# Sample-group value products of a two-layer decoder step: blocks by key block, two batches interleaved page by page

## Chip, cores and metric

The kernel runs on one NeuronCore of a Trainium2 chip. The metric is the device time of one execution in microseconds (us). Engines go by short names: PE is TensorE's matmul stream and PEld its weight loads, DVE is VectorE, ACT is ScalarE, POOL is GpSimd, SP is SyncE. SP and POOL also issue the DMAs that matter here.

## What is computed

One inference step of a 2-layer decoder over 256 prompt tokens and a sample group of 8 batches with 4 new tokens each. The part that the change touches is the sample group's sparse attention over a paged cache of 2048 past keys (16 pages of 128 keys per batch):

```python
k_sel = jnp.where(sel, ck[layer, phys].astype(k.dtype), gather(k, nidx))
v_sel = jnp.where(sel, cv[layer, phys].astype(v.dtype), gather(v, nidx))

def sparse_attend(q, k_sel, v_sel, valid):
    B, Tq = q.shape[:2]
    qg = q.reshape(B, Tq, C_KV_HEADS, C_HEADS // C_KV_HEADS, HEAD_DIM)
    s = jnp.einsum('bqgrd,bqkgd->bqgrk', qg, k_sel).astype(jnp.float32) * (HEAD_DIM ** -0.5)
    s = jnp.where(valid[:, :, None, None, :], s, -jnp.inf)
    p = jax.nn.softmax(s, axis=-1).astype(v_sel.dtype)
    o = jnp.einsum('bqgrk,bqkgd->bqgrd', p, v_sel)
    return o.reshape(B, Tq, C_DIM)
```

The kernel doesn't gather the selected keys. It reads all pages of keys and of values, and a mask brings the weights of keys that were not selected to zero.

## The kernel before

Each engine has a program of its own, and semaphores order them. The eight batches are two groups (`grp`) of four (`b4`). A *block* is four pages of one batch, 512 keys: 512 KB of keys or of values in float32. There are four key blocks (`kb`) per batch, so a layer reads 64 blocks: 32 of keys, then 32 of values. All go through `kvring`, a ring of four slots in SBUF.

**Loading.** `kv_blocks` (L365) walks over the 64 blocks on two queues. SP issues pages 0 and 1 of each block and POOL pages 2 and 3, each page a 128 KB DMA with a page number read from a table first. From the fifth block on, each queue first waits for `kvblock_free`, which PE raises when it has read the block that lay in this slot. For values the order was batch by batch: `kb, b4 = i % 4, i // 4`, so four blocks in a row belong to one batch.

**Keys.** The scores of a block are two float32 products with a stationary operand of 32 columns (the batch's 32 rows of queries), written to the 32 PSUM partitions of that batch. Neighbouring blocks are of different batches, so they use different 32-column strips of the array. The profile shows each float32 product as two records.

**Values.** When the masked softmax of a group is ready (`sample_exp`), PE transposes it (L476) and ACT copies it to SBUF as `ptg` (L1240, `sample_probsT`). Then come the products of the group, 64 over 16 blocks: for batch `b4`, for block `kb`, for page `p`, one product of 128 keys x 32 rows of weights (stationary) with 128 keys x 256 value columns (moving), accumulated in the 32 partitions of the batch. All 16 products of a batch are in one strip of the array. A short product with the batch's own new tokens (32 rows, `vtok`) closes each batch. `mark("kvblock_free")` hangs the release of a block on its last product. After both groups ACT and DVE take the result, PE transposes it, and DVE prepares the recurrent branch; PE has only short stretches of work in the time that follows.

`block_in` (L700) makes PE wait until both queues' DMAs for the slot have landed; the slot number is `nblk % 4`. A DMA here is 128 KB, and `in_v` is the cache of values in HBM, `in_k` that of keys, `arena` the SBUF region in which the ring lies, `bank` a PSUM bank.

Of the kernel before, what the change touches and what calls it, by code (L numbers as in the profile page):

```python
# [168 lines left out]
def build(nc, io, marks, found):  # L169
    ctx = ExitStack()  # L170
    with ctx:
# [103 lines left out]
        kvring = Carve(kv_at)(4, 1024)  # L275
# [89 lines left out]
        def kv_blocks(eng, ln, who, mine, L, lo, hi):  # L365

            for n in range(lo, hi):
                name, grp, i = "kv"[n // 32], n // 16 % 2, n % 16
                kb, b4 = (i // 4, i % 4) if name == "k" else (i % 4, i // 4)
                if n >= 4:  # L370
                    eng.wait_ge(*ln.after("kvblock_free"))
                for p in mine:
                    at = page(who, 4 * grp + b4, 4 * kb + p) + L * NPHYS
                    if name == "k":
                        dst = kvring[:, n % 4, :].rearrange("p (g k) -> p g k", g=2)[:, :, PAGE * p:PAGE * (p + 1)]
                        src = io["k"][bass.ds(at, 1)].rearrange("a p (g k) -> (a p) g k", g=2)
                    else:
                        dst, src = kvring[:, n % 4, 256 * p:256 * (p + 1)], one(io["v"][bass.ds(at, 1)])
                    eng.dma_start(dst, src).then_inc(*ln.up(f"{who}_kvblock_in{n % 4}", 16))  # L379
# [80 lines left out]
        def _(eng):  # L460
# [11 lines left out]
            def mm(out, lhsT, rhs, start=True, stop=True):  # L472
                state["last"] = nc.tensor.matmul(out, lhsT, rhs, start=start, stop=stop, skip_group_check=True)  # L473
# [9 lines left out]
            def mark(name):  # L483

                if state["last"] is not None:
                    state["last"].then_inc(*pe.up("pe_step"))
                    state["last"] = None
                pe.mark(name)
# [72 lines left out]
            def body(L):  # L561
# [135 lines left out]
                def block_in():  # L697

                    slot = nblk % 4
                    eng.wait_ge(*pe.next(f"sp_kvblock_in{slot}", 32))  # L700
                    eng.wait_ge(*pe.next(f"pool_kvblock_in{slot}", 32))
                    return slot
# [28 lines left out]
                for grp in range(2):  # L731
                    eng.wait_ge(*pe.after("sample_exp"))
                    for j in range(0, 17, 4):
                        ps = use("A")
                        for i in range(j, min(j + 4, 17)):
                            n = P if i < 16 else NSM
                            tr(ps[0:n, P * (i - j):P * (i - j + 1)], scg[grp][:, P * i:P * i + n])
                        last().then_inc(*pe.up("bankA_full"))
                    eng.wait_ge(*pe.after("sample_probsT"))
                    ps = use("V")  # L740
                    for b4 in range(4):
                        rows, to = slice(32 * b4, 32 * b4 + 32), ps[32 * b4:32 * b4 + 32, 0:256]
                        for kb in range(4):
                            vblk_ = kvring[:, block_in(), :]
                            for p in range(4):
                                mm(to, ptg[grp][:, 4 * kb + p, rows], vblk_[:, 256 * p:256 * p + 256],
                                   kb == 0 and p == 0, False)
                            nblk += 1
                            mark("kvblock_free")
                        mm(to, ptg[grp][0:NSM, 16, rows], vtok[0:NSM, 2, :], False, True)  # L750
                    last().then_inc(*pe.up("bankV_full"))
                for grp in range(2):
# [1321 lines left out]
```

## Time and profile before

| | us |
|---|---|
| median of 3 runs | 2787.44 (2785.91 to 2789.9) |
| the profiled execution, its own time | 2783.58 |
| its span, first to last instruction | 2781.9 |
| value products of layer 0, two groups, first to last PE record | 648.8 to 716.9 |
| the same of layer 1 | 2031.2 to 2098.6 |

The profile is of one execution. A stretch of the span is read engine by engine: who is busy, and what ended the waits of who is not. PE is busy for 84% of the span, but in the value stretches "busy" says little by itself, since records of neighbouring products overlap; the times at which records begin, and the times at which DMAs are issued, say more.

### The profile page before, as it was taken

How to read it: one execution, taken by the hardware profiler on the slowest of the kernel's cores; microseconds unless marked ns; L12 is line 12 of the kernel's file. 1: busy time of each engine (PE TensorE's matmuls, PEld its weight loads, DVE VectorE, ACT ScalarE, POOL GpSimd, SP SyncE). 2: the span in 40 equal slices, each digit the busy share in tenths (PEclk: the TensorE clock that was granted, in tenths of full speed). 3: DMA queues.
4: the chain of work that ended last, by engine and by line, in shares of the span. 5: the costliest groups of instructions: out<-in, count | busy, mean ns of one | idle time of the engine just before them, and what ended most of it. 6: DMA issues, size and time to landing. Idle time of an engine off the chain costs nothing. (4 is left out here: it accounts for less than half of the span.)

```text
span 2781.9 us, 37052 instructions
## 1 busy us (share of the span) xinstructions
PE 2346.6 (84%) x14712; PEld 1905.7 (69%) x14712; DVE 1390.9 (50%) x1908; ACT 746.5 (27%) x1017; POOL 242.0 (9%) x414
## 2 busy tenths in 40 slices
PE   5999999659669598899879999896594795988997
PEld 5998761414258498899879977523142694978997
DVE  4552131893554655554555522328936526555545
ACT  3332120201121233333433311202011212433333
POOL 1000004243100000000000000042330000000000
PEclk9999995888788599999999999868786986999999
DMA  5444332464200044344445433234551000443453
GB/s 199 171 170 145 125 116 66 129 177 145 69 1 16 17 167 156 132 167 169 166 144 179 167 136 123 104 92 127 146 180 33 1 17 33 182 162 126 167 174 117
DMA packets 119534, 341.78 MB, mean 123 GB/s; under 512 B 18145, under 2 KB 75618, under 8 KB 88002
## 3 DMA queue, kind: packets, MB, share of 16 engines
q1 hardware_dynamic: 98482, 292.56, 30.5%
q0 software_dynamic: 17312, 41.78, 5.0%
q10 hardware_dynamic: 3568, 5.07, 0.5%
q8 instruction: 117, 1.92, 0.3%
q14 instruction: 55, 0.45, 0.0%
HBM read 334.28 MB, written 5.07 MB: 122 GB/s over the span
## 5 line engine op out<-in xcount | busy, mean ns | idle before, releaser
L473 PE MATMUL bank<-arena_r 128*128 128x288 f32 x3648 | 945.5, 296 | 126.7 <-DVE h_r L1423 52.3
L473 PE MATMUL bank<-arena_r,ring_r 128*128 128x288 f32 x2944 | 875.9, 298 | 0.0
L473 PEld LDWEIGHTS bank<-arena_r 128*128 128x128 f32 x3648 | 655.3, 191 | 130.6 <-DVE h_r L1423 54.9
L473 PE MATMUL bank<-arena 128*128 128x128 f32 (+13 forms) x3256 | 599.2, 382 | 75.6 <-DMA arena<-in_k 25.9
L473 PE MATMUL bank<-h_r,arena_r 128*128 128x288 f32 x1920 | 573.1, 298 | 0.0
L473 PEld LDWEIGHTS bank<-arena_r,ring_r 128*128 128x128 f32 x2944 | 561.9, 191 | 0.0
L473 PEld LDWEIGHTS bank<-arena 128*32 128x32 f32 (+8 forms) x3256 | 306.7, 167 | 361.5 <-issue 167.9
L1418 DVE TENSOR_TENSOR ring_r<-ring,arena_r 128x2048 fp32r<-128x2048 f32 x200 | 451.7, 2288 | 189.1 <-ACT arena_r L1089 166.9
L1089 ACT ACTIVATE arena_r<-ring 128x2048 fp32r<-128x2048 f32 x200 | 379.8, 1912 | 458.0 <-PE bank L473 457.0
L473 PEld LDWEIGHTS bank<-h_r,arena_r 128*128 128x128 f32 x1920 | 367.7, 192 | 0.0
L473 PE MATMUL bank<-h,ring 128*128 128x288 f32 (+2 forms) x1280 | 319.9, 411 | 13.3 <-DVE h L1433 13.3
L473 PEld LDWEIGHTS bank<-h,ring 128*128 128x128 f32 (+2 forms) x1280 | 240.2, 189 | 89.9 <-DVE h L1433 14.2
L1448 DVE TENSOR_TENSOR arena<-bank,arena 128x288 f32<-128x288 f32 x88 | 40.3, 458 | 271.8 <-PE bank L473 271.8
L363 POOL DMA_DIRECT2D arena<-in_ki x128 | 66.9, 522 | 846.4 <-PE bank L473 799.9
L473 PE MATMUL bank<-arena,cst 128*128 128x288 f32 (+3 forms) x100 | 50.1, 664 | 82.1 <-DVE arena L1605 51.6
L476 PE MATMUL bank<-cst,arena 128*128 128x128 f32 (+1 forms) x230 | 46.6, 356 | 72.3 <-DVEq L335 38.3
L379 POOL DMA_DIRECT2D arena<-in_k x128 | 90.7, 709 | 154.1 <-PE bank L473 103.7
L473 PEld LDWEIGHTS bank<-arena,cst 128*128 128x128 f32 (+2 forms) x100 | 25.2, 265 | 105.9 <-DVE arena L1605 51.8
L1480 DVE TENSOR_SCALAR tmp<-bank 128x288 f32<-128x288 f32 (+1 forms) x14 | 6.2, 457 | 177.2 <-PE bank L473 177.1
L476 PEld LDWEIGHTS bank<-cst,arena 128*128 128x128 f32 (+1 forms) x230 | 35.8, 180 | 80.6 <-DVEq L335 40.0
L473 PE MATMUL bank<-tmp,cst 128*128 128x288 f32 (+1 forms) x188 | 57.3, 459 | 39.8 <-ACT tmp L1095 30.5
L1110 ACT ACTIVATE arena<-bank 128x288 f32<-128x288 f32 x88 | 36.3, 413 | 188.1 <-PE bank L473 188.1
(262 smaller groups left out, 1746.0 us busy)
## 6 DMA issues: line engine op xcount, KB each, us to landing
ring<-in_w SPq DMA_DIRECT2D x240, 1024.0 KB, 4.9
arena<-in_k SPq DMA_DIRECT2D x128, 128.0 KB, 3.6
arena<-in_k POOLq DMA_DIRECT2D x128, 128.0 KB, 3.4
arena<-in_v SPq DMA_DIRECT2D x128, 128.0 KB, 3.2
arena<-in_v POOLq DMA_DIRECT2D x128, 128.0 KB, 3.2
arena<-in_ki POOLq DMA_DIRECT2D x128, 32.0 KB, 2.0
arena<-in_ki SPq DMA_DIRECT2D x128, 32.0 KB, 2.0
arena<-in_s POOLq DMA_DIRECT2D x2, 1024.0 KB, 5.1
```

The costliest lines, as they stand in the source:

```text
L363: eng.dma_start(kiring[0:HD, n % 4, PAGE * p:PAGE * (p + 1)], one(io["ki"][bass.ds(at, 1)])).then_inc(*ln.up(f"{who}_kiblock_in{n % 4}", 16))
L379: eng.dma_start(dst, src).then_inc(*ln.up(f"{who}_kvblock_in{n % 4}", 16))
L473: state["last"] = nc.tensor.matmul(out, lhsT, rhs, start=start, stop=stop, skip_group_check=True)
L476: state["last"] = nc.tensor.transpose(out, in_, C("ident")[0:in_.shape[0], 0:in_.shape[0]])
L1089: a(as_r(slab_r[:, m_ % ROUNDED, :]), ring[:, SPLIT[m_] % SLOTS, :], ACT.Copy).then_inc(*ac.up("act_step"))
L1110: a(hid[:, j, :], ps[:, 0:T], ACT.Silu).then_inc(*ac.up("bankA_free"))
L1418: tt(as_r(w_), w_, as_r(slab_r[:, m_ % ROUNDED, :]).bitcast(F32), ALU.subtract).then_inc(*ve.up("dve_step"))
L1448: tt(hid[:, j, :], take()[:, 0:T], hid[:, j, :], ALU.mult).then_inc(*ve.up("bankV_free"))
L1480: ts(sq[0:m, 4 + i, :], take()[0:m, 0:T], 1.0 / HD, EPS, ALU.mult, ALU.add).then_inc(*ve.up("bankV_free"))
```

## The change

Values are walked through in the order that keys already have, key block by key block with the four batches inside. PE takes two blocks at once, of batches 0 and 1, then of batches 2 and 3: it waits for both, and goes page by page with one product of the one batch and one of the other. Both blocks are released behind the last product of the pair. The closing products of the four batches come together at the group's end. The count of products and of DMAs is unchanged, and so is the size of each.

```diff
-                kb, b4 = (i // 4, i % 4) if name == "k" else (i % 4, i // 4)
+                kb, b4 = i // 4, i % 4
@@ in the tensor program
-                    for b4 in range(4):
-                        rows, to = slice(32 * b4, 32 * b4 + 32), ps[32 * b4:32 * b4 + 32, 0:256]
-                        for kb in range(4):
-                            vblk_ = kvring[:, block_in(), :]
+                    quads = [(slice(32 * b4, 32 * b4 + 32), ps[32 * b4:32 * b4 + 32, 0:256]) for b4 in range(4)]
+                    for kb in range(4):
+                        for pair in (quads[0:2], quads[2:4]):
+                            pages_ = []
+                            for _ in pair:
+                                pages_.append(kvring[:, block_in(), :])
+                                nblk += 1
                             for p in range(4):
-                                mm(to, ptg[grp][:, 4 * kb + p, rows], vblk_[:, 256 * p:256 * p + 256],
-                                   kb == 0 and p == 0, False)
-                            nblk += 1
+                                for (rows, to), vblk_ in zip(pair, pages_):
+                                    mm(to, ptg[grp][:, 4 * kb + p, rows], vblk_[:, 256 * p:256 * p + 256],
+                                       kb == 0 and p == 0, False)
                             mark("kvblock_free")
+                            mark("kvblock_free")
+                    for rows, to in quads:
                         mm(to, ptg[grp][0:NSM, 16, rows], vtok[0:NSM, 2, :], False, True)
```

TensorE's program before, where the value products of a layer's first group begin. `bank4` is the group's PSUM bank, `sp_kvblock_in0` and `pool_kvblock_in0` are the two queues' semaphores of ring slot 0:

```order
L473 MATMUL bank4<-arena 32x256 [waits sp_kvblock_in0,pool_kvblock_in0,bankV_free,bankA_free]
L473 MATMUL bank4<-arena 32x256 x3
L473 MATMUL bank4<-arena 32x256 [waits pool_kvblock_in1,sp_kvblock_in1]
L473 MATMUL bank4<-arena 32x256 x3
L473 MATMUL bank4<-arena 32x256 [waits pool_kvblock_in2,sp_kvblock_in2]
L473 MATMUL bank4<-arena 32x256 x3
L473 MATMUL bank4<-arena 32x256 [waits pool_kvblock_in3,sp_kvblock_in3]
L473 MATMUL bank4<-arena 32x256 x4
```

The same place in the changed kernel:

```order
L473 MATMUL bank4<-arena 32x256 [waits pool_kvblock_in0,sp_kvblock_in1,sp_kvblock_in0,pool_kvblock_in1,bankV_free,bankA_free]
L473 MATMUL bank4<-arena 32x256 x7
L473 MATMUL bank4<-arena 32x256 [waits sp_kvblock_in3,pool_kvblock_in3,pool_kvblock_in2,sp_kvblock_in2]
L473 MATMUL bank4<-arena 32x256 x7
L473 MATMUL bank4<-arena 32x256 [waits sp_kvblock_in1,pool_kvblock_in1,pool_kvblock_in0,sp_kvblock_in0]
```

Before, a wait for one slot stood ahead of every four products. Now a wait for two slots stands ahead of every eight, in which the two batches alternate. The programs of SP and POOL have the same instructions in the same places; only the page that each of their value DMAs fetches is another.

## Rows read from the trace of the kernel before

**Rows 1.** Instructions in order of time, PE, layer 0's values: start, length, what, idle before.
```profile
648.76 29.00 PE L473 MATMUL bank<-arena 128*32 128x256 f32 x118 [1.19 <-ACT arena L1240]
678.08 4.16 PE L473 MATMUL bank<-arena 128*32 128x256 f32 x18 [0.32 <-DMA arena<-in_v]
682.16 2.08 PE L476 MATMUL bank<-cst,tmp 128*128 128x128 f32 x17
685.44 11.42 PE L473 MATMUL bank<-arena 128*32 128x256 f32 x50 [1.20 <-ACT arena L1240]
697.52 19.47 PE L473 MATMUL bank<-arena 128*32 128x256 f32 x86 [0.67 <-DMA arena<-in_v]
716.93 0.44 PE L476 MATMUL bank<-cst,arena 128*128 128x128 f32 x2
```

**Rows 2.** Stretches of layer 0: groups one and two and what lies around.
```profile
core 0: us, PE busy (x) PEld busy (x) DVE busy (x) ACT busy (x) POOL busy (x), PEclk, DMA share, GB/s
648.70:682.20 33.50, 33.08 (x137) 14.81 (x137) 10.51 (x38) 0.01 (x1) 15.96 (x30) 0.93 0.74 221
...
685.40:717.00 31.60, 30.84 (x137) 14.01 (x138) 0.00 (x0) 0.00 (x0) 12.90 (x24) 1.00 0.67 205
717.00:790.00 73.00, 27.59 (x68) 15.73 (x69) 58.15 (x97) 14.88 (x23) 1.20 (x2) 0.56 0.01 2
```

**Rows 3.** Layer 1's values in order of time: PE, its first and last rows.
```profile
2031.24 28.96 PE L473 MATMUL bank<-arena 128*32 128x256 f32 x118 [1.19 <-ACT arena L1240]
...
2098.60 0.44 PE L476 MATMUL bank<-cst,arena 128*128 128x128 f32 x2
```

**Rows 4.** Stretches, PE alone: busy, granted clock, DMA share, GB/s.
```profile
534.00:536.00 2.00, 1.93 (x17) 1.00 0.45 90
536.00:541.00 5.00, 0.00 (x0) 1.00 0.90 323
541.00:544.40 3.40, 3.04 (x6) 0.50 0.81 250
544.40:600.00 55.60, 47.35 (x136) 1.00 0.86 251
648.76:653.60 4.84, 4.84 (x12) 0.50 0.00 0
653.70:716.90 63.20, 60.92 (x278) 1.00 0.77 233
```

**Rows 5.** A stretch of layer 0's values without a pause, PE alone.
```profile
666.60:673.30 6.70, 6.70 (x33) 1.00 0.88 265
```

**Rows 6.** Key products of layer 0 in order of time, PE.
```profile
533.99 1.94 PE L473 MATMUL bank<-arena 128*32 128x512 f32 x16
...
551.77 1.88 PE L473 MATMUL bank<-arena 128*32 128x512 f32 x4 [0.43 <-DMA arena<-in_k]
...
557.16 3.35 PE L473 MATMUL bank<-arena 128*32 128x512 f32 x8 [1.45 <-DMA arena<-in_k]
```

**Rows 7.** POOL's value DMAs of layer 0 in order of time, after each group's start.
```profile
653.34 0.54 POOL L379 DMA_DIRECT2D arena<-in_v  x1 [50.02 <-PE bank L473]
654.24 0.54 POOL L379 DMA_DIRECT2D arena<-in_v  x1 [0.36 <-issue]
...
688.32 0.54 POOL L379 DMA_DIRECT2D arena<-in_v  x1 [4.15 <-PE bank L473]
689.22 0.54 POOL L379 DMA_DIRECT2D arena<-in_v  x1 [0.36 <-PE bank L473]
690.12 0.54 POOL L379 DMA_DIRECT2D arena<-in_v  x1 [0.37 <-issue]
691.02 0.54 POOL L379 DMA_DIRECT2D arena<-in_v  x1 [0.36 <-PE bank L473]
...
693.12 0.54 POOL L379 DMA_DIRECT2D arena<-in_v  x1 [0.36 <-issue]
```

**Rows 8.** The same in layer 1, the first one.
```profile
2035.84 0.54 POOL L379 DMA_DIRECT2D arena<-in_v  x1 [50.10 <-PE bank L473]
```

**Rows 9.** POOL's fourth DMA after a pause, by tile: issued at 656.65, 691.02, 2039.10, 2073.24.
```profile
DMA to landing us min/median/max: 2.9/2.9/2.9
...
DMA to landing us min/median/max: 3.8/3.8/3.8
...
DMA to landing us min/median/max: 3.0/3.0/3.0
...
DMA to landing us min/median/max: 3.2/3.2/3.2
```

**Rows 10.** By tile: all layer 0 value DMAs from 650 on, then POOL's of 693.12.
```profile
DMA to landing us min/median/max: 1.9/3.1/4.3
...
DMA to landing us min/median/max: 4.3/4.3/4.3
```

**Rows 11.** PEld in order of time: blocks in one strip, a closing product, the next batch.
```profile
664.15 1.44 PEld L473 LDWEIGHTS bank<-arena 128*32 128x32 f32 x8 [0.49 <-issue]
666.00 0.13 PEld L473 LDWEIGHTS bank<-arena 32*32 32x32 f32 x2 [0.41 <-issue]
666.54 1.43 PEld L473 LDWEIGHTS bank<-arena 128*32 128x32 f32 x8 [0.41 <-issue]
```

**Rows 12.** SP's value DMAs of layer 0 in order of time, from group two's start.
```profile
687.82 8.71 SPq L379 DMA_DIRECT2D arena<-in_v  x10
```

## The prediction, made before the changed kernel ran

> **What bounds the kernel now.** I read the stretches first, since the share over the whole span mixes stages. In layer 0's value stretches [rows 2] PE is busy for 33.1 of 33.5 us and for 30.8 of 31.6 us, ACT does nothing, DVE has 10.5 us of unrelated work in the first and none in the second. In the 73 us behind them DVE is busy for 58 us: it waited for the values. So a microsecond gained or lost in these stretches is one of the whole kernel, in both layers. They last from 648.76 to 716.93 and from 2031.24 to 2098.60 [rows 1, 3], 135.5 us of 2783.6.
>
> What bounds the stretches is read from starts, not from busy time. A pause-free piece has 33 records in 6.70 us with two cut at its edges [rows 5], so a record begins each 0.216 us or so (6.70/31) at the granted clock 1.0 (2.4 GHz). A block is 8 records, 1.73 us of PE. POOL issues its DMAs 0.90 us apart when it has no wait [rows 7], two per block, so 1.80 us per block. PE waited for values twice in layer 0, for 0.32 and 0.67 us [rows 1]. PE at 1.73, POOL at 1.80, DMA engines at a share of 0.74 over the first group: the stage is nearly balanced. Taking time off PE alone can't give much, and what matters is the turn of the ring.
>
> **Part one: do neighbours overlap?** At 533.99 four key blocks lay ready, and their 16 records of 512 columns took 1.94 us [rows 6]. With one block at hand, four such records take 1.88 us (551.77). So four blocks of four strips ran in the time of one, side by side. Value records in one strip follow each other. Now two strips alternate: 16 records of a pair in 8 steps of 0.216, 1.73 us where two blocks took 3.46.
>
> Here a rule of the Trainium skill speaks against the full factor of two. Its page "TensorE: Matmul & The Clock Gate", section "Part 3: Packing small matmuls — row/col tiling", says that products start and end strictly in program order. A float32 product is two records, so the second record of the one batch would hold back the first of the other, and a pair would take nine steps, not eight. The row of 1.94 us stands against it here, for by such an order four blocks of four records would have needed 13 steps of 0.43.
>
> **Part two: the turn of the ring.** This is the term that decides. Before, every slot was freed by its own block: four stages in flight. Now the ring is two slots of two blocks. A pair's refill can't be issued before the whole pair is multiplied, and the pair can't be started before both blocks have landed. One round of such a pair, all from the rows of before:
>
> 1. From PE's first record to POOL's first refill: group two began at 685.44, and POOL, which was waiting, issued at 688.32 [rows 1, 7]: 2.88 us for 8 steps, the last record's end, the wait and the page number. A pair has 8 steps too: 2.88.
> 2. POOL's three further DMAs, since it has four per pair now: 3 x 0.90 = 2.70 (688.32 to 691.02).
> 3. The fourth one's way: 2.9, 3.8, 3.0, 3.2 us in the four places of before where a fourth DMA follows a pause [rows 9], mean 3.2. The median of all is 3.1, the ends 1.9 and 4.3 [rows 10].
> 4. From landing to PE's first record: DMA of 693.12 with 4.3 gives 697.4, PE went on at 697.52 [rows 1, 7, 10]: 0.1.
>
> Sum 2.88 + 2.70 + 3.2 + 0.1 = 8.9 us for a round, in which two pairs pass, four blocks: 2.22 us per block. POOL's own pace would be 7.2 us per round, so POOL stands still for 1.7 us of each. Before, a block's round was 2.88 + 0.90 + 3.2 + 0.1 = 7.1 us for four slots, 1.77 us per block, about POOL's pace: it just fitted.
>
> Layer 0: POOL's first refill is at 653.34 as before, as the first pair takes the 8 slow steps that the first block took. The pairs 0, 2, 4 ... 14 hang on each other. Pair 14's refill begins six rounds later, at 653.34 + 53.4 = 706.7, its last page lands 5.9 later at 712.6. Pair 15's four POOL DMAs are 3.6 behind (4 x 0.90): 716.2. Then 0.1, 8 steps with the last record's end 1.9 (2.88 less about 1.0 of waiting and page number on POOL), and the closing products. These drain the strips once: from the last weight load of a block to the next batch's it was 666.54 - (664.15 + 1.44) = 0.95 with one closing product between [rows 11], of which some 0.6 is beyond the normal step. All four together: 0.6, an estimate from these three rows. 716.2 + 0.1 + 1.9 + 0.6 = 718.8. The middle adds about 0.5: group one ends near 683.2, 1.0 later than before, the 3.28 us of transposes and ACT's copy [rows 1] bring PE to 686.5, when pair 8 has been there for 0.5 us. End 719.3 against 716.93: +2.4. Layer 1: everything is 1382.5 later (2035.84 - 653.34) [rows 8], so 2101.8 against 2098.60: +3.2. Together +5.6 us. The gains are inside this: PE's 27 us of steps saved per layer (16 pairs x 1.73) and three of four closing drains per group (3 x 0.6) only turn into waiting for `in_v`.
>
> **Part three: the clock.** PE worked without a pause; now it works 1.7 us and stands for some 1.9 and 3.5 us in turn (the pairs of a round are 3.6 and 5.3 apart). In the trace the clock stayed at 2.4 GHz through pauses of up to 1.45 us [rows 4, 6], and it fell to 1.2 GHz after the 5.4 us pause at 536 to 541.4 [rows 4]. A pause of 3.5 lies between. A pair at 1.2 GHz takes 8 x 0.43 instead of 8 x 0.216, +1.7 us (0.43 from 12 records in 4.84 us at 648.76, with one cut [rows 4]). On the other side, the first pair of a layer packs more work into the slow start, and the clock may rise earlier than at 653.6: 0 to -1.7 per layer. I take one slow pair per layer, +1.7, less 1.2 for the rise and for slow pairs that fall outside the chain: +0.5 per layer, +1 in all. The Trainium skill's page named above tells in its section "HAM oscillation — how this bites in real kernels" of a kernel whose clock fell at each wait for DMA between bursts, the same danger; no row here has pauses of this length in series.
>
> Everything else costs nothing: the DMAs have the same sizes and count, and the register loads on SP and POOL are the same. SP starts half a microsecond ahead of POOL (687.82 against 688.32) and ten of its DMAs take 8.71 us, the same pace as POOL's [rows 7, 12], so it lands ahead. Work behind the values starts later by what the stretch loses; DVE and ACT have no slack there.
>
> Sum: 2783.58 + 5.6 + 1 = about 2790 for a run like the profiled one. That run lies 3.9 under the median, so against the median: 2787.44 + 6.6 = **2794**.
>
> **Rivals.** A. *POOL's pace.* If the ring never held POOL back, 55 more DMAs of 0.90 after 653.34 end at 703; with 3.2 + 0.1 + 1.9 + 0.6 and a microsecond for the middle the end is near 710, 7 us earlier per layer: 2774. It needs a way of 1.5 us for the fourth DMA (7.2 - 2.88 - 2.70 - 0.1), below the 1.9 minimum [rows 10]. 6%.
>
> B. *Shorter ways.* The DMA engines move less per time (four blocks in 8.9 us are 236 GB/s, against 265 in the busy stretch [rows 5]), so the fourth DMA may need 2.6. The round is 8.3, 14 rounds less 0.6 are -8.4: 2785. Break-even is at 2.8 us. The 2.9 and 3.0 speak for it, the 3.8 against. 26%.
>
> C. *The clock falls in most rounds.* A slow pair in each of 14 rounds: +24, less the one counted: 2814; in half of them 2802. For it: pauses of 3.5 us; against: PE runs two strips at once when it runs. 14%.
>
> D. *Strict order of products*, nine steps: 14 x 0.216 = +3: 2797. 3%. The interleave doing nothing at all would be 16 steps, +24, 2818, which the 1.94 us row excludes.
>
> **How the numbers follow.** The forecast, a round of 8.7 to 9.2 and few slow pairs, has 51%, with 2790 to 2799 as its own range. What a measurement of this kernel can tell from no change is 0.2%, 5.6 us: slower is over 2793.0, faster under 2781.9. Slower: 33 of the 51, with C and D: 0.50. Faster: A and some 6 of B: 0.12. The rest is within: 0.38. The range leaves out A, and the upper half of C: 2782 to 2808. It is wide because 14 rounds multiply every tenth of a microsecond.
>
> **What would show it.** Right: PE's value records in bursts of 16 within some 1.9 us (or of 32 at a layer's start), pauses before them put down to `in_v`, some 1.9 and 3.5 us long; PE's wait for in_v up from about 1 us to 20 and more per layer; POOL's DMAs in groups of four or eight with waits for PE between; ends near 719 and 2102; the transfer rate near 235 GB/s. Wrong: POOL without waits (A), landings of the fourth DMA under 2.8 us (B), granted clock 0.5 inside the value stretches beyond their start (C), bursts of 1.95 us (D). If the way of the fourth DMA is not near 3.2, the step that failed is item 3; if other pairs start before both blocks are in, it is the model of the ring.

## The result, and the profile of the changed kernel

| | before | changed |
|---|---|---|
| median of 5 runs each, one chip | 2787.44 us (2782.63 to 2790.45) | 2815.62 us (2805.47 to 2819.12) |
| profiled execution, span | 2781.9 us | 2811.5 us |
| value stretch of layer 0, first value record to the transposes behind | 68.2 us | 82.1 us |
| the same of layer 1 | 67.4 us | 80.8 us |

The changed kernel is slower: ratio 1.0087, 95% interval 1.0069 to 1.0105, which is 19 to 29 us; the medians lie 28.2 us apart. The two value stretches together went from 135.5 to 162.9 us. Their +27.4 us is nearly all of the 29.6 us by which the two profiled executions differ, so the rest of this document is about these two places.

The groups of instructions that touch the change, first of the kernel before (columns: line, engine, operation, tile, count; then busy time, mean ns of one; then idle time ahead and what ended it):

```profile
L473 PE MATMUL bank<-arena 128*32 128x256 f32 x512 | 119.9, 391 | 6.3 <-ACT arena L1240 4.5 <-DMA arena<-in_v 1.6
L379 POOL DMA_DIRECT2D arena<-in_v x128 | 68.9, 538 | 161.8 <-PE bank L473 126.2 <-issue 35.5
```

The same groups of the changed kernel:

```profile
L473 PE MATMUL bank<-arena 128*32 128x256 f32 x512 | 86.7, 530 | 72.4 <-DMA arena<-in_v 70.0 <-ACT arena L1245 2.4
L379 POOL DMA_DIRECT2D arena<-in_v x128 | 69.0, 539 | 188.3 <-PE bank L473 147.7 <-issue 40.6
```

PE's time for the value products fell by 33 us, and its wait for values rose from 1.6 to 70.0 us. POOL waits 21.5 us longer for PE. So PE waits for DMAs whose issue waits for PE: a ring that turns too slowly. The mean of one record went up (391 to 530 ns) although neighbours now overlap: the busy time counts overlapping records once, the mean does not, and a part of the records now runs at the lower clock, as shown below. The order of time shows how it turns. PE in the changed kernel, first rows of layer 0's values, then of layer 1's second group; they answer to [rows 1, 3]:

```profile
650.95 5.28 PE L473 MATMUL bank<-arena 128*32 128x256 f32 x32 [1.18 <-ACT arena L1245]
661.61 5.92 PE L473 MATMUL bank<-arena 128*32 128x256 f32 x32 [5.38 <-DMA arena<-in_v]
672.55 3.63 PE L473 MATMUL bank<-arena 128*32 128x256 f32 x16 [5.02 <-DMA arena<-in_v]
676.78 1.92 PE L473 MATMUL bank<-arena 128*32 128x256 f32 x16 [0.60 <-DMA arena<-in_v]
683.69 5.50 PE L473 MATMUL bank<-arena 128*32 128x256 f32 x40 [4.99 <-DMA arena<-in_v]
689.12 2.08 PE L476 MATMUL bank<-cst,tmp 128*128 128x128 f32 x17
...
716.12 6.10 PE L473 MATMUL bank<-arena 128*32 128x256 f32 x32 [4.83 <-DMA arena<-in_v]
726.78 6.34 PE L473 MATMUL bank<-arena 128*32 128x256 f32 x40 [4.57 <-DMA arena<-in_v]
733.05 0.44 PE L476 MATMUL bank<-cst,arena 128*128 128x128 f32 x2
...
2091.02 1.92 PE L473 MATMUL bank<-arena 128*32 128x256 f32 x16 [3.13 <-DMA arena<-in_v]
2094.65 1.92 PE L473 MATMUL bank<-arena 128*32 128x256 f32 x16 [1.71 <-DMA arena<-in_v]
2099.90 5.45 PE L473 MATMUL bank<-arena 128*32 128x256 f32 x32 [3.33 <-DMA arena<-in_v]
2110.61 3.34 PE L473 MATMUL bank<-arena 128*32 128x256 f32 x16 [5.26 <-DMA arena<-in_v]
2115.00 1.92 PE L473 MATMUL bank<-arena 128*32 128x256 f32 x16 [1.06 <-DMA arena<-in_v]
```

Two patterns stand here. From 2091.02 to 2099.90 a round of two pairs takes 8.88 us, with two bursts of 1.92 and pauses of 1.71 and 3.33. Everywhere else a round takes 10.6 to 11.2: the first burst of a round is long (3.63 at 672.55 against 1.92 for the same 16 records), the second follows at once or within 1.1 us, and then comes one pause of 4.3 to 5.9 us. The stretches of the changed kernel give the clock (PE alone: busy, granted clock, DMA share, GB/s):

```profile
656.30:661.50 5.20, 0.00 (x0) 0.80 0.87 255
661.60:665.20 3.60, 3.59 (x18) 0.50 0.57 192
...
650.90:689.10 38.20, 22.16 (x136) 0.71 0.56 169
694.20:733.10 38.90, 23.78 (x137) 0.70 0.59 180
...
2091.00:2096.60 5.60, 3.84 (x32) 1.00 0.65 201
2096.60:2099.90 3.30, 0.00 (x0) 1.00 0.79 250
2099.90:2105.40 5.50, 5.45 (x32) 0.69 0.49 165
```

The burst behind a 5 us pause runs at 0.50 (1.2 GHz). The one good round is at 1.00, and it ends in the pause of 3.30 us; in the burst behind that pause the mean clock is 0.69, and its first refill on POOL, which needs eight steps of that burst, comes at 2104.45, 4.55 us after its start and not 2.9. POOL shows the turn of layer 0's ring; these are the first DMAs of the rounds, three or seven others lie between:

```profile
655.56 0.54 POOL L379 DMA_DIRECT2D arena<-in_v  x1 [50.41 <-PE bank L473]
...
666.20 0.54 POOL L379 DMA_DIRECT2D arena<-in_v  x1 [3.48 <-PE bank L473]
...
677.14 0.54 POOL L379 DMA_DIRECT2D arena<-in_v  x1 [4.08 <-PE bank L473]
...
688.07 0.54 POOL L379 DMA_DIRECT2D arena<-in_v  x1 [4.05 <-PE bank L473]
...
720.70 0.54 POOL L379 DMA_DIRECT2D arena<-in_v  x1 [4.17 <-PE bank L473]
```

Six rounds lie between 655.56 and 720.70, 10.86 us each. By the items of the prediction, with what is measured here: PE's start to POOL's issue 666.20 - 661.61 = 4.59 (2.88 + 1.71 for the slow clock), three more issues 2.70, the fourth DMA's way 3.2, 3.5, 3.7, 3.8, 3.6 and 3.2 in six places, mean 3.5, and 0.1. The sum is 10.9.

### The profile page after: what moved, and what is told of

It is laid out like the page before. It is cut to its first block and busy times, and to the rows that moved or that the text cites. A ratio compares the mean times of both kernels' runs of the same rounds, so it can differ in the third digit from the quotient of the medians.

```text
span 2811.5 us, 37052 instructions
## 1 busy us (share of the span) xinstructions
PE 2311.3 (82%) x14712; PEld 1891.7 (67%) x14712; DVE 1390.5 (49%) x1908; ACT 746.6 (27%) x1017; POOL 242.3 (9%) x414
## 3 DMA queue, kind: packets, MB, share of 16 engines
q8 instruction: 117, 1.92, 0.3%
## 5 line engine op out<-in xcount | busy, mean ns | idle before, releaser
L473 PE MATMUL bank<-arena 128*128 128x128 f32 (+13 forms) x3256 | 561.1, 404 | 141.3 <-DMA arena<-in_v 70.0
L473 PEld LDWEIGHTS bank<-arena 128*32 128x32 f32 (+8 forms) x3256 | 290.5, 173 | 405.4 <-issue 249.2
L473 PE MATMUL bank<-h,ring 128*128 128x288 f32 (+2 forms) x1280 | 320.4, 412 | 13.3 <-DVE h L1438 13.3
L473 PE MATMUL bank<-arena,cst 128*128 128x288 f32 (+3 forms) x100 | 49.5, 657 | 82.1 <-DVE arena L1610 51.6
```

## The experiments

**Theory.** Two things cost time, and neither is the new order or the alternation of batches. One is that two slots are waited for and released together, so a round lasts 8.9 us where the four single slots needed 7.1 (+6 us). The other is that PE stands still in that round, the clock falls, the first pair of each round takes 1.7 us more, and the longer round keeps the pause long (+20 us). **Rival one:** the order by key block, or two strips in turn, is itself slower (DMAs, records, drains). **Rival two:** the ring alone, with its longer transfers, makes the loss, and the clock only goes along with it.

Each run is compared with the kernel before on the same chip. The diffs are against the changed kernel unless said otherwise. Totals also move in parts of the program that no edit touches: outside the value stretches the profiled execution of the changed kernel is 2.2 us longer than before's, and those of the runs are 2.5 us (run 5) to 11 us (run 4) longer. So beside the total I give the sum of the two value stretches, which for before is 135.5.

**Run 1, the order alone.** Blocks are read by key block, but waited for, multiplied and released one at a time:

```diff
-                        for pair in (quads[0:2], quads[2:4]):
-                            pages_ = []
-                            for _ in pair:
-                                pages_.append(kvring[:, block_in(), :])
-                                nblk += 1
+                        for rows, to in quads:
+                            vblk_ = kvring[:, block_in(), :]
                             for p in range(4):
-                                for (rows, to), vblk_ in zip(pair, pages_):
-                                    mm(to, ptg[grp][:, 4 * kb + p, rows], vblk_[:, 256 * p:256 * p + 256],
-                                       kb == 0 and p == 0, False)
-                            mark("kvblock_free")
+                                mm(to, ptg[grp][:, 4 * kb + p, rows], vblk_[:, 256 * p:256 * p + 256],
+                                   kb == 0 and p == 0, False)
+                            nblk += 1
                             mark("kvblock_free")
```

> The changed kernel with the pairing taken out: values still come key block by key block, so neighbouring blocks are in other strips of the array, but each block is waited for, multiplied and released by itself. Theory T (the loss is the release of two blocks at a time, which lengthens a round of the ring to 8.9 us, and the clock that falls in the pauses this makes): the loss goes away altogether; POOL's pace of 1.80 us per block binds, a layer's value stretch ends 28 x 1.80 = 50.4 us after POOL's first refill plus 3.2 + 0.1 + 1.9 + 0.6 and about 1 in the middle, so it lasts 61 to 64 us from PE's first record where it was 68 before, granted clock 1.0 after the start: 4 to 13 us faster than the kernel before, 2775 to 2783. Rival R1 (the new order of the values, or products in alternating strips, is what costs): as slow as the changed kernel, near 2815. Rival R2 (PE was the bound before, order is neutral): no change, 2787.

Measured: 2784.76 us, ratio 0.9988 (0.9979 to 0.9997). Stretches 133.1. PE in order of time, pieces of layer 0:

```profile
650.20 7.01 PE L473 MATMUL bank<-arena 128*32 128x256 f32 x32 [1.19 <-ACT arena L1241]
658.96 1.89 PE L473 MATMUL bank<-arena 128*32 128x256 f32 x8 [1.74 <-DMA arena<-in_v]
```

The order by key block is no loss; it is the part that helps a little. The gain is under the forecast: the stretches last 66.0 and 67.1 us, where 61 to 64 were expected. Blocks that lie ready overlap, but once the four of the start are used up, PE meets each block as it lands, and PE waits at POOL's and the DMAs' pace. The eight records of one block in one strip take 1.89 us. That is the yardstick for the 1.92 us in which the changed kernel does sixteen.

**Run 2, work in the pauses.** Six more products behind every pair, in columns that nobody reads, to keep PE's clock up without touching the ring. Each of them starts a sum of its own in the partitions in which the values are being summed, and the kernel's output then is no longer the reference's; the value DMAs and their order are the changed kernel's.

```diff
                             mark("kvblock_free")
+                            for f in range(6):
+                                rows, to = pair[0][0], ps[pair[0][0], 256:512]
+                                mm(to, ptg[grp][:, f, rows], vtok[:, 0, :])
+                            state["last"] = None
```

> The changed kernel with six products more behind each pair, in one strip, into the 256 columns of the PSUM bank that nobody reads; they wait for no DMA and release nothing, and take 12 x 0.216 = 2.6 us at 2.4 GHz. Theory T: PE's pauses shrink under 1.5 us, the clock stays at 2.4 GHz inside the stretches, and a round of two pairs is 8.9 to 9.2 us instead of 10.9: 14 rounds x 1.7 to 2.0 less, so about 24 us faster than the changed kernel, 2789 to 2796, though PE has more work. If the clock is not part of the loss (rival R3: the round is 10.9 because of the transfers alone): rounds stay at 10.9 or more and the time is 2815 to 2825.

Measured: 2806.42 us, ratio 1.0068 (1.005 to 1.0086). Stretches 153.7, 9.2 less than the changed kernel's, with 96 products more per layer. The total misses the range. The mean clock in group two of layer 0 (691.9 to 727.8) was 1.00, against 0.70 in the changed kernel. The products behind each group's last pair stand in the way of the end: 12 records of 0.216 are 2.6 us, in four groups 10.4. That makes this run a poor gauge of the ring, and run 7 repeats it without them.

**Run 3, release in pairs alone.** Before's order and strips, but two blocks are waited for and released together (diff against the kernel before):

```diff
-                        for kb in range(4):
-                            vblk_ = kvring[:, block_in(), :]
+                        for half_ in range(2):
+                            pages_ = []
+                            for _ in range(2):
+                                pages_.append(kvring[:, block_in(), :])
+                                nblk += 1
...
+                            mark("kvblock_free")
                             mark("kvblock_free")
```

> The kernel before, in its own order and without interleaving (all four blocks of a batch in one strip), but PE waits for two blocks and releases two blocks at a time. Theory T: a round is 0.1 + 16 steps of 0.216 and the last record's end and POOL's reaction (1.73 + 2.88 = 4.6) + 2.70 + 3.2 to 3.5 = 10.6 to 10.9 at 2.4 GHz for four blocks, so 2.7 us per block instead of 1.95: +20 to +26 us, 2808 to 2814, with the clock staying at 2.4 GHz since PE works 7 us of each 10.8. Rival R1 (order or interleaving costs, not the release): no change, 2787.

Measured: 2850.55 us, ratio 1.0232 (1.0217 to 1.0248). Stretches 196.2, far above what I expected. PE in order of time in layer 0:

```profile
650.70 10.02 PE L473 MATMUL bank<-arena 128*32 128x256 f32 x34 [1.19 <-ACT arena L1245]
663.65 10.35 PE L473 MATMUL bank<-arena 128*32 128x256 f32 x34 [2.94 <-DMA arena<-in_v]
677.12 10.44 PE L473 MATMUL bank<-arena 128*32 128x256 f32 x34 [3.12 <-DMA arena<-in_v]
```

The first DMAs of POOL's first two rounds in the same kernel:

```profile
657.68 0.54 POOL L379 DMA_DIRECT2D arena<-in_v  x1 [52.25 <-PE bank L473]
...
670.96 0.54 POOL L379 DMA_DIRECT2D arena<-in_v  x1 [6.13 <-PE bank L473]
```

And the stretch of the second burst (PE alone, columns as above):

```profile
663.65:674.00 10.35, 10.35 (x34) 0.73 0.41 118
```

In layer 1's second group the same kernel ran otherwise:

```profile
2120.82 3.61 PE L473 MATMUL bank<-arena 128*32 128x256 f32 x16 [1.05 <-DMA arena<-in_v]
...
2131.25 3.61 PE L473 MATMUL bank<-arena 128*32 128x256 f32 x16 [2.17 <-DMA arena<-in_v]
...
2142.00 3.61 PE L473 MATMUL bank<-arena 128*32 128x256 f32 x16 [2.74 <-DMA arena<-in_v]
```

Release in pairs alone is enough to make the kernel slower, in before's own order of products. The expectation missed twice. First, its sum was short: 2.65 to 2.73 us per block instead of 1.95 are 39 to 43 us over the 56 blocks of both layers, and it had entered 20 to 26. Second, I had expected the clock to stay up, but in most of the run the pauses of 2.9 and 3.1 us were followed by slow bursts too. In layer 1's second group the mean clock was 1.00 (2120.8 to 2164.0), and the rounds there are 10.43, 10.75 and 10.47 us, close to the sum's 10.6 to 10.9; all others are 12.1 to 13.6. So one kernel shows the round at both levels of the clock. In layer 0, from PE's start to POOL's first refill it takes 670.96 - 663.65 = 7.3 us, and the round is 670.96 - 657.68 = 13.3. At 2.4 GHz a pair without overlap has 16 steps of 0.216, so the 2.88 becomes 4.6; 2.7 us of this round are the slow clock. With the alternation the same pair costs the ring 8 steps less, and the changed kernel's stretches are 33.3 us shorter than this run's. So the alternation pays back about half of what releasing in pairs costs.

**Run 4, four together.** The same coupling carried to its end: all four slots are waited for, multiplied in turn, and released together:

```diff
-                        for pair in (quads[0:2], quads[2:4]):
-                            pages_ = []
-                            for _ in pair:
-                                pages_.append(kvring[:, block_in(), :])
-                                nblk += 1
-                            for p in range(4):
-                                for (rows, to), vblk_ in zip(pair, pages_):
+                        pages_ = []
+                        for _ in quads:
+                            pages_.append(kvring[:, block_in(), :])
+                            nblk += 1
+                        for p in range(4):
+                            for (rows, to), vblk_ in zip(quads, pages_):
...
+                        for _ in quads:
                             mark("kvblock_free")
```

> The four batches' blocks of one key block interleaved page by page: waits for all four slots, releases all four. The suspected cost doubled. Theory T: no transfer runs beside the products; a round of four blocks is 0.1 + 2.88 (4.6 at 1.2 GHz) + 7 x 0.90 + 3.5 = 12.8 at 2.4 GHz and 14.5 at 1.2 GHz, and since each pause is over 9 us the clock is low in all: 7 rounds a layer x 14.5 = 101 us against 68 before: +50 to +66 us, 2838 to 2853. Rival R1 (alternating strips or the order cost a fixed sum): about as the changed kernel, 2815.

Measured: 2862.52 us, ratio 1.0264 (1.0249 to 1.028). Stretches 205.9. PE in order of time:

```profile
650.88 3.64 PE L473 MATMUL bank<-arena 128*32 128x256 f32 x32 [1.18 <-ACT arena L1244]
664.99 3.64 PE L473 MATMUL bank<-arena 128*32 128x256 f32 x32 [10.46 <-DMA arena<-in_v]
```

Four blocks take 14.1 us, as the sum of the items says within 0.4. The stretches cost 70.4 us more than before, 4.4 beyond the +66 at which my range ended, since the last burst of each layer comes on top of seven rounds. The rest of the excess arose outside the stretches.

**Run 5, half blocks.** The alternation stays, the coupling goes. A slot now holds two pages of one batch and the same two of its neighbour; PE waits for one slot, alternates within it, and releases it alone:

```diff
+                pages_of = (lambda p: (kb, 2 * (i // 2 % 2) + p % 2, 2 * (i % 2) + p // 2)) if name == "v" else (lambda p: (kb, b4, p))
                 if n >= 4:
                     eng.wait_ge(*ln.after("kvblock_free"))
                 for p in mine:
-                    at = page(who, 4 * grp + b4, 4 * kb + p) + L * NPHYS
+                    kb_, b_, p_ = pages_of(p)
+                    at = page(who, 4 * grp + b_, 4 * kb_ + p_) + L * NPHYS
@@ in the tensor program
...
+                            for hf in range(2):
+                                vblk_ = kvring[:, block_in(), :]
+                                for p in range(4):
+                                    (rows, to), pg = pair[p % 2], 2 * hf + p // 2
+                                    mm(to, ptg[grp][:, 4 * kb + pg, rows], vblk_[:, 256 * p:256 * p + 256],
+                                       kb == 0 and pg == 0, False)
                                 nblk += 1
+                                mark("kvblock_free")
```

> The changed kernel with its interleaving kept, and the ring's turn as before: a slot now holds two pages of one batch and the same two of its neighbour, so two strips still alternate page by page, but one slot of 512 KB is waited for and released at a time. Same DMAs, other page order. Theory T (release of two slots at a time and the clock it brings down): the loss goes away. A slot's round is 0.1 + 4 steps of 0.216 and the end and POOL's reaction (2.0) + 0.90 + 3.3 = 6.3 us, shorter than POOL's pace of 7.2 for four, so POOL and the DMA engines bind at 1.85 to 2.0 us per slot as in the run with the order only; pauses of about 1 us, clock 1.0 inside the stretches: 2780 to 2786. Rival R1 (alternating strips cost by themselves): near 2815.

Measured: 2775.11 us, ratio 0.9957 (0.9941 to 0.9972). Stretches 125.7, 9.8 less than before and 37.2 less than the changed kernel. The total is under the expected range, and the clock was not at 1.0 as expected. PE in order of time in layer 0:

```profile
650.93 5.20 PE L475 MATMUL bank<-arena 128*32 128x256 f32 x32 [1.19 <-ACT arena L1245]
657.53 1.06 PE L475 MATMUL bank<-arena 128*32 128x256 f32 x8 [1.40 <-DMA arena<-in_v]
```

Its two groups as stretches, PE alone:

```profile
650.90:684.00 33.10, 24.02 (x146) 0.76 0.80 246
686.30:715.60 29.30, 18.67 (x137) 0.82 0.70 216
```

And POOL's value DMAs as a group of instructions:

```profile
L381 POOL DMA_DIRECT2D arena<-in_v x128 | 68.9, 538 | 150.2 <-PE bank L475 106.3 <-issue 43.9
```

The same alternating products in the same bank, with the same number and size of DMAs, are now faster than the kernel before. Together with run 1 this rules out rival one. POOL waits 41 us less for PE than in the changed kernel. The ring's own round for one slot is short, by the items 4 steps or 0.86, 1.15 for the record's end, wait and page number, then 0.90 + 3.2 + 0.1: 6.2 us for four slots, 1.55 each, under POOL's 1.80. The clock also fell here at times (0.76 and 0.82), and by the same items it should cost the ring next to nothing, an estimate: with four steps of 0.43 the sum is 7.1 us, 1.77 per slot, still under POOL's pace.

**Run 6, four batches in a slot.** The same with one page of each of the four batches per slot:

```diff
                 kb, b4 = i // 4, i % 4
+                pages_of = (lambda p: (kb, p, i % 4)) if name == "v" else (lambda p: (kb, b4, p))
@@ in the tensor program
...
+                        for pg in range(4):
+                            vblk_ = kvring[:, block_in(), :]
                             for p in range(4):
+                                rows, to = quads[p]
+                                mm(to, ptg[grp][:, 4 * kb + pg, rows], vblk_[:, 256 * p:256 * p + 256],
+                                   kb == 0 and pg == 0, False)
+                            nblk += 1
                             mark("kvblock_free")
```

> As the run with half blocks, but a slot holds one page of each of the four batches, so four strips alternate and PE needs 2 steps of 0.216 per slot instead of 4 or 8. Theory T with POOL and the DMA engines as the bound of the stretch: no further gain, within 3 us of the run with half blocks, unless the clock falls, as PE now works only 0.5 of each 1.9 us: then a slot's steps are 0.86 instead of 0.43, still hidden, so no loss either: 2779 to 2787. Rival R2 (PE's work is on the path): 5 us or more faster than half blocks.

Measured: 2780.35 us, ratio 0.9972 (0.9962 to 0.9982). Stretches 123.5, the shortest of all, 2.2 less than run 5, but the total is 5 us above run 5. This was lost outside of the value stretches, most of it between them: from the end of layer 0's to the start of layer 1's are 1320.6 us here and 1314.2 in run 5. The cause stays open. PE in order of time:

```profile
658.89 1.08 PE L475 MATMUL bank<-arena 128*32 128x256 f32 x8 [0.59 <-DMA arena<-in_v]
660.73 1.08 PE L475 MATMUL bank<-arena 128*32 128x256 f32 x8 [0.76 <-DMA arena<-in_v]
```

Two stretches, PE alone:

```profile
653.00:677.80 24.80, 13.96 (x105) 0.50 0.91 278
687.90:709.80 21.90, 13.74 (x104) 0.50 0.79 244
```

PE is at 1.2 GHz through almost all of it, and it costs the ring nothing: a slot needs 1.08 us of PE and most come every 1.7 to 1.9 us. So the slow clock by itself need not be a loss. It costs where PE's steps are waited for: in the ring's round of the changed kernel, and here in the 17 records of transposes between the groups, which take 3.39 and 3.71 us instead of before's 2.08.

**Run 7, work between the pairs only.** Run 2's products, but none behind a group's last pair, and without a start of their own, so that the sums beside them stay whole:

```diff
                             mark("kvblock_free")
+                            if kb < 3 or pair[0] is quads[0]:
+                                for f in range(6):
+                                    rows, to = pair[0][0], ps[pair[0][0], 256:512]
+                                    mm(to, ptg[grp][:, f, rows], vtok[:, 0, :], False, False)
+                                state["last"] = None
```

> The changed kernel with six products more between pairs (2.6 us at 2.4 GHz), none behind a group's last pair, where they stood in the way of the group's end in the first run of this kind. In that run the clock stayed at 2.4 GHz inside the stretches, rounds were 8.5 to 9.8 us (10.9 in the changed kernel), and 2 x 2.6 us per layer of the products behind the last pairs were paid. Theory T: those 10 us go, 2806 becomes 2796 (2793 to 2800), 18 to 22 us faster than the changed kernel, which is then the clock's share of the loss; what is left to the kernel before, 7 to 10 us, is the share of the release in pairs. Rival R3 (transfers alone): 2806 or more.

Measured: 2802.89 us, ratio 1.0057 (1.0035 to 1.0078). Stretches 144.8. POOL in order of time, the first DMAs of layer 0's rounds:

```profile
654.17 0.54 POOL L379 DMA_DIRECT2D arena<-in_v  x1 [49.87 <-PE bank L473]
...
662.93 0.54 POOL L379 DMA_DIRECT2D arena<-in_v  x1 [1.04 <-PE bank L473]
...
671.64 0.54 POOL L379 DMA_DIRECT2D arena<-in_v  x1 [1.48 <-PE bank L473]
...
691.00 0.54 POOL L379 DMA_DIRECT2D arena<-in_v  x1 [2.46 <-PE bank L473]
```

PE in order of time, two of group two's rounds:

```profile
688.11 7.99 PE L473 MATMUL bank<-arena 128*32 128x256 f32 x56 [1.20 <-ACT arena L1250]
697.56 7.96 PE L473 MATMUL bank<-arena 128*32 128x256 f32 x56 [1.46 <-DMA arena<-in_v]
```

The busy parts of both groups as stretches, PE alone:

```profile
654.50:684.80 30.30, 29.21 (x201) 1.00 0.79 236
688.10:722.10 34.00, 29.75 (x220) 1.00 0.66 203
```

With 168 products more than the changed kernel, the value stretches are 18.1 us shorter. The releases, the waits and the DMAs are the same; the clock is 1.00 throughout, and POOL's rounds are 8.76 and 8.71 in group one, and PE's is 9.45 (688.11 to 697.56) in group two, not 10.9. This speaks against rival two: the ring alone makes about a third of the loss at most. The stretches came as expected, 18.1 us under the changed kernel's (18 to 22) and 9.3 over before's (7 to 10). The total did not, and was above my range: the profiled execution is only 11.0 us shorter than the changed kernel's, as the rest of the program took 7.1 us more. Some of the 9.3 is the extra products' own: a second pair starts 4.3 us or more behind the first (8 steps and 12 more of 0.216), where POOL brings it 3.6 behind, and POOL's refills for the second pairs start up to 4.8 behind the first's (671.64, 676.45). So each group's end may be up to 1.2 late, in four groups 4.8. By this estimate the ring alone costs between 4.5 and 9.3 us, and the clock between 18.1 and 22.9 of the 27.4. The direct sum agrees: six rounds of layer 0 at 10.86 instead of 8.9 are 11.8, and five of layer 1, where one took 8.88, are 9.8, together 21.6. Of what arose outside the values, 6 us lie in the program's last part. Some 4 of them are short pieces of PE's work that stood at the high clock in before and at the low one here: the same 16 records of 128 columns took 2.05 us at 2265.63 in before and 3.57 at 2278.96 here, the same 8 records of 288 columns 2.21 at 2318.40 and 3.70 at 2334.18. Why the clock lay otherwise there stays open.

In short, with the sums of the value stretches against before's 135.5:

| kernel | what a slot's release waits for | clock in the bursts behind the pauses | stretches |
|---|---|---|---|
| run 1, order alone | its own 8 steps | mostly high | -2.4 |
| run 5, half blocks | its own 4 steps | falls at times, covered | -9.8 |
| run 6, four batches in a slot | its own steps | low, covered | -12.0 |
| run 7, changed, PE kept at work | 8 steps for two slots | high | +9.3 |
| changed | 8 steps for two slots | low but in one round | +27.4 |
| run 3, pairs, one strip | 16 steps for two slots | low in part, high in layer 1's second group | +60.7 |
| run 4, four slots | 8 steps for four slots | low | +70.4 |

## Why the prediction was wrong

It forecast 2794 in a range of 2782 to 2808, and the time was 2815.62. The sign was the likelier one given; the size was not in the range.

*What bounds the kernel, and Part one: right.* The value stretches took the loss almost one to one. Neighbours in two strips overlap fully: 16 records of a pair take 1.92 us where 8 records in one strip take 1.89 (run 1). Nine steps instead of eight would have been 1.89 + 0.216 = 2.11, so rival D's order did not hold here. The rule that the prediction took from the Trainium skill, page "TensorE: Matmul & The Clock Gate", section "Part 3: Packing small matmuls — row/col tiling", that products end strictly in program order, is against this measurement, and the measurement decides.

*Part two, the turn of the ring: right, with one item a little short.* At 2.4 GHz the changed kernel's one undisturbed round took 8.88 us against 8.9. Item 1 was 2.88, and run 7 has 691.00 - 688.11 = 2.89. Item 3 was 3.2 and measured 3.5 on average, up to 3.8. The forecast +5.6 lies in the 4.5 to 9.3 that the ring costs alone.

*Part three, the clock: this step failed.* "I take one slow pair per layer" was a choice between bounds, and it took the wrong end. In every round of both layers but one, the first pair ran wholly or partly at 1.2 GHz. The size of the term was right (1.7 us per slow pair forecast, 4.59 - 2.88 = 1.71 measured); the count was 1 per layer and should have been 6 or 7. With "less 1.2" for the rise, +1 in all was entered where the clock costs 18 to 23. What was missed is a feedback that the rows of before already allowed to work out:

1. The ring starts with both of its pairs full, so PE does 32 records at once, in 5.28 us, and the first pair's refill is complete 10.5 us after PE's first record (655.56 + 2.70 + 3.2 less 650.95). The first pause is not 1.9 or 3.5 but 5.38 us. The prediction knew that a pause of 5.4 brings the clock down [rows 4].
2. A pair at 1.2 GHz takes 3.6 us, and the next pair lands four DMAs of 0.90, 3.6 us, behind it. So the slow pair fills exactly the pause between the two pairs, and the whole idle time of the round is collected in one pause: 10.9 - 3.6 - 1.9 = 5.4. The forecast's 1.9 and 3.5 are the pauses of a round in which the clock is already high: the one such round had 1.71 and 3.33.
3. That pause brings the clock down again. The slow round keeps itself up. Where PE did get a round at 2.4 GHz (2091 to 2100), the burst behind the pause of 3.33 us at its end ran at 0.69 in the mean again. What let that one round run at 2.4 GHz is not shown: a pause of 3.13 us stands before it, and one of 3.05 us, in the same place of layer 0, before a slow burst (16 records in 3.26 us at 694.25).

The Trainium skill describes this in "TensorE: Matmul & The Clock Gate", section "HAM oscillation — how this bites in real kernels": bursts parted by waits for DMA, each burst cold again. The trace agrees, with 0.50 behind the pause at 656 to 661.5. The prediction cited it as a danger and gave it no weight, as no row had such pauses in series. That the whole of a loop is periodic was the reason to give it the most.

*The rivals.* C, "the clock falls in most rounds", is what happened, at its forecast price (2814), and had 14%. A and B did not come: POOL waits in each round, and the fourth DMA's way got longer, not shorter, though the transfer rate fell to 169 and 180 GB/s in the two groups of layer 0, under the 235 forecast. B's price also counts 14 rounds where the sum of the forecast has 12, six per layer; 12 would have made it 2787. The range ended at 2808 because only half of C was taken in; with one mechanism that either runs in every round or in none, half of it is no likely case.

## What to carry to other kernels

In a prefetch ring like this one, slots are better released one by one: joining two of four for one wait and one release cost more here than the doubled rate of TensorE brought, and mixing the two batches' pages inside each slot (run 5) kept the overlap without the joint release and beat both kernels. When a change makes a steady engine stop and go, work out the whole round at both levels of the clock: if the slow round's pause is as long as one that was seen to bring the clock down, the slow round is the likelier forecast. And a faster engine in a loop of transfers is to be priced by what its steps are worth in the round, not by its busy time, which fell by 33 us here while the kernel lost 28.

## What the runs showed of the hardware that was not expected

- In run 3 pauses of 2.9 and 3.1 us, between bursts of 10.0 to 10.4 us in which PE had no pause, were followed by a mean clock of 0.73 in the next burst. In before's value stretches the pauses of up to 1.20 us left it at 1.00 [rows 1, 4].
- The length of one pause did not settle it. In run 3 a pause of 1.97 us was followed by a burst at 0.82 (703.3 to 712.6), and pauses of up to 2.74 us in layer 1's second group left the clock at 1.00. In the changed kernel the burst behind 3.05 us was at 0.58 (694.2 to 697.5), and the one behind 3.13 us at 1.00 (2091.0 to 2093.0).
- In run 6 the clock stayed at 0.50 for 24.8 and 21.9 us although eight records came mostly every 1.7 to 1.9 us with pauses of 0.3 to 1.7 us. In run 7 bursts of 8 us with pauses of up to 1.5 us between them ran at 1.00.
- Four strips run side by side as two do: 32 records of four batches took 3.64 us at 1.2 GHz (run 4), 8 steps of 0.43 and the last record's end.
